# Output projection: the tokens' low parts on GpSimd, and a choice round moved into an earlier step

### What does this kernel compute?

```python
# layer 0: cat = [conv branch, window attention]; layer 1: cat = axial attention
mix = cat @ w_out                                        # 1024 -> 1024, float32
x   = layer_norm(ALPHA * x + mix, ln1_g, ln1_b)
aff = softmax(x @ moe_router)                            # 16 experts
g, idx = lax.top_k(aff.T, cap)                           # cap = 64 (prompt), 128 (sample)
# then each expert's SwiGLU on its picks, scatter-add, second layer_norm
```

### What does the change do?

The low parts of all tiles but the first are made on GpSimd, each behind the power of the norm, and signalled by a semaphore of their own; VectorE no longer makes them. GpSimd's loop is written out. The step of the second prompt tile (step 10) runs three choice rounds where it ran two, so 8 rounds run inside the projection and 8 open the experts' stage. The changes:

```diff
-SOON_ROUNDS = SAMPLE_ROUNDS - 1
+SOON_ROUNDS = SAMPLE_ROUNDS
...
+        a_low_next = c.sem("a_low_next")
...
             def _(pool):
                 pool.memset(half[:], -0.5).then_inc(const, 1)
                 pool.wait_ge(const, 1)
-                with pool.Fori(0, TILES // 2) as i:
-                    for u in range(2):
-                        t = i * 2 + u
-                        pool.wait_ge(var_ready, t + 1)
+                for t in range(TILES + 1):
+                    if t:
+                        pool.wait_ge(var_ready, t)
                         pool.tensor_tensor(mv[:, 3:4], mv[:, 2:3], half[:], ALU.pow).then_inc(rstd_ready, 1)
+                    if t + 1 < TILES:
+                        a = Tile(0, t + 1)
+                        pool.wait_ge(a_high, a.t + 1)
+                        pool.tensor_tensor(al[:, a.slot, :, :], cat[:, :, tile_rows(a.t)], ah[:, a.slot, :, :].bitcast(F32), ALU.subtract).then_inc(a_low_next, 1)
...
                     if h == 0 and blocks[0] == 0:
-                        pe.wait_ge(a_low, at.t + 1)
+                        if at.t == 0:
+                            pe.wait_ge(a_low, 1)
+                        else:
+                            pe.wait_ge(a_low_next, at.t)
                         pe.wait_ge(res_done, at.t + 1)
...
-                    if following:
-                        low(at.next())
                     if routed:
                         v.wait_ge(r_done, old.t + 1)
...
-                    rounds({GROUP_TILES[1] + 1: 1, GROUP_TILES[1] + 2: 2, GROUP_TILES[1] + 3: 2, TILES: 1}.get(at.t, 0))
+                    rounds({GROUP_TILES[1] + 1: 1, GROUP_TILES[1] + 2: 3, GROUP_TILES[1] + 3: 2, TILES: 1}.get(at.t, 0))
```

### Where does the old version spend its time?

The page is one execution under the profiler, slowest core; times in us unless marked ns, Lnnn a source line. Parts: engine busy times, 40 slices in busy tenths (PEclk is TensorE's granted clock), DMA queues, the critical chain, the costliest instruction groups (busy, mean ns, idle before and its releaser), DMA issues. The chain is left out here.

```text
span 3621.0 us, 51889 instructions
## 1 busy us (share of the span) xinstructions
PE 3283.7 (91%) x18920; PEld 2736.9 (76%) x18920; DVE 2542.6 (70%) x4003; ACT 2038.9 (56%) x2847; POOL 385.1 (11%) x333
## 2 busy tenths in 40 slices
PE   9996779599999999978987899999879999999993
PEld 7883468499999999966873466657669999999992
DVE  4988955776676766747766788875677676676765
ACT  3117942366666666643437787872256666666664
POOL 0000011101111111102210000001111111111102
PEclk9997989799999999998998999999989999999996
DMA  3001223577787877753322110004377777777864
GB/s 127 31 33 43 67 67 122 205 247 252 241 257 244 257 248 245 244 163 111 109 78 76 36 41 23 23 18 141 116 266 248 246 258 249 250 244 246 258 214 160
DMA packets 361480, 588.87 MB, mean 163 GB/s; under 512 B 18064, under 2 KB 284432, under 8 KB 359824
## 3 DMA queue, kind: packets, MB, share of 16 engines
q1 hardware_dynamic: 340112, 511.77, 42.2%
q0 software_dynamic: 14336, 50.34, 6.2%
q10 hardware_dynamic: 6912, 25.17, 1.7%
HBM read 505.44 MB, written 78.64 MB: 161 GB/s over the span
## 5 line engine op out<-in xcount | busy, mean ns | idle before, releaser
L1297 PE MATMUL h_ps<-xT,high 128*128 128x384 f32 x3584 | 1066.4, 360 | 2.7 <-DVE xT L1419 2.7
L1415 DVE TENSOR_TENSOR low<-raw,high 128x2048 fp32r<-128x2048 f32 x384 | 877.2, 2285 | 155.4 <-ACT high L1359 148.4
L1298 PE MATMUL h_ps<-xT,low 128*128 128x192 f32 x3584 | 907.2, 253 | 0.0
L1359 ACT ACTIVATE high<-raw 128x2048 fp32r<-128x2048 f32 x384 | 734.5, 1914 | 283.4 <-PE yp_ps L1330 176.2
L1298 PEld LDWEIGHTS h_ps<-xT,low 128*128 128x128 f32 x3584 | 687.2, 192 | 1.3
L1297 PEld LDWEIGHTS h_ps<-xT,high 128*128 128x128 f32 x3584 | 676.3, 189 | 5.0 <-issue 3.5
L1470 DVE TENSOR_TENSOR gate_up<-h_ps,cross 128x384 f32<-128x384 f32 x256 | 142.8, 558 | 285.8 <-ACT cross L1378 285.8
L1378 ACT ACTIVATE cross<-h_ps 128x384 f32<-128x384 f32 x256 | 125.3, 489 | 265.2 <-PE h_ps L1301 265.1
L202 DVE SCALAR_TENSOR_TENSOR cat<-glu,taps,cat 128x272 f32<-128x272 f32 (+33 forms) x480 | 256.7, 605 | 0.0
L1969 DVE TENSOR_REDUCE col<-s_ps 128x1 f32<-128x1024 f32 (+1 forms) x192 | 200.5, 1044 | 62.8 <-PE s_ps L1915 62.3
L2012 ACT ACTIVATE p<-s_ps,col 128x1024 f32<-128x1024 f32 (+1 forms) x192 | 186.3, 970 | 58.4 <-DVE col L1969 58.4
(11 more groups left out here) (264 smaller groups left out, 5901.7 us busy)
## 6 DMA issues: line engine op xcount, KB each, us to landing
raw<-moe_w_gate SPq DMA_DIRECT2D x128, 1024.0 KB, 5.4
raw<-moe_w_up SPq DMA_DIRECT2D x128, 1024.0 KB, 7.9
raw<-moe_w_down SPq DMA_DIRECT2D x128, 1024.0 KB, 6.9
rows_x<-x ACTq DMA_DIRECT2D x24, 512.0 KB, 2.6
rows_acc<-ax ACTq DMA_DIRECT2D x24, 512.0 KB, 2.8
r<-rows_acc SPq DMA_DIRECT2D x24, 512.0 KB, 5.7
rows_qT_parts<-q_turned SPq DMA_DIRECT2D x12, 1024.0 KB, 4.0
q<-rows_qT_parts SPq DMA_DIRECT2D x24, 512.0 KB, 3.8
```

The source lines that it names most:

```text
L1297: nc.tensor.matmul(ps, wh[:, n, k, :], xT[:, u, place(k), :, :].rearrange("p s n -> p (s n)"), start=(k == 0), stop=False)
L1298: nc.tensor.matmul(ps[:, 0:SLOTS], wl[:, n, k, :], xT[:, u, place(k), 0, :], start=False, stop=False)
L1359: nc.scalar.activation(split_view(high, at), piece_view(at), ACT.Copy).then_inc(high_ready, 1)
L1415: nc.vector.tensor_tensor(split_view(low, at), piece_view(at), split_view(high, at).bitcast(F32), ALU.subtract).then_inc(low_ready, 1)
```

### How fast was the old version?

| | us |
|---|---|
| median of 3 runs | 3623.01 (3619.44 to 3623.72) |
| the profiled execution, its own time | 3622.85 |
| span of its profile | 3621.0 |
| TensorE matmul busy | 3283.7 (91%) |
| VectorE busy | 2542.6 (70%) |
| ScalarE busy | 2038.9 (56%) |
| GpSimd busy | 385.1 (11%) |
| output projection, layer 0: first to last product start | 498.3 to 652.6 |
| output projection, layer 1: first to last product start | 2442.3 to 2604.1 |

### What was expected?

The prediction took both output projections to be bound by TensorE, a tile repeating after about 13.0 us. Its terms summed to -0.1 to -0.6 us for each of two layers, about -0.5 us: 3623 us, range 3618 to 3640.

### Did it help?

Run time stayed within half a per cent, up by 0.42%.

The changed kernel takes 3639.42 us (median of 5 runs, 3636.85 to 3641.23) beside 3623.72 us before (5 runs, 3619.44 to 3627.18): 1.0042 times the time before, 95% interval 1.0032 to 1.0053. It is slower by about 16 us. The profiled execution took 3641.0 us, its span is 3639.2 us.

The account below looks back on a forecast made before the run.

Parts of the forecast that it names:

- the low parts buy no time on VectorE, and that GpSimd delivers them in time: Output projections: VectorE idles, so removing its 1.22 us subtraction buys nothing; GpSimd's low part is due some 8 us after its power.
- the chain of norm, exponential and probabilities has 1.6 us of slack: Projection tile: probabilities done at 2547.95 us, transpose started at 2549.54; the change advances the probabilities only 0.1 to 0.4 us.
- The step that failed: Projection tiles: GpSimd's subtraction was taken not to block VectorE's shifted row fully, since a 20-column power left a row's 1.28 us.
- the way to end slower: Projection: subtraction blocks VectorE's shifted row, probabilities 2.3 us later, 0.7 past slack, nine tiles, two layers: about 3636 us; slower 0.38.
- the case without it: Both layers without GpSimd holding VectorE off: about -0.5 us in all, no visible change, 3623 us; within 0.2% 0.58.
- The term of the round that failed: Projection's end: third round pushes the tail 1.6 to 2.0 us; experts' chain 2.13 us shorter; sum -0.1 to -0.6 us a layer.

### Why was the prediction wrong?

The main cause of the slowdown is that GpSimd's subtraction holds VectorE's shifted row off: the row takes 3.33 us instead of 1.29. With the choice round undone and the subtraction left on GpSimd the kernel is still 13.4 us slower than before; with the subtraction moved behind the row and all else kept it is 4.9 us slower. The remaining 2 to 5 us come with the choice round that was moved from the opening of the experts' stage into the projection; alone it costs 4.1 us.

- **That the low parts buy no time on VectorE, and that GpSimd delivers them in time**: right. The subtraction takes 2.38 us on GpSimd (1.22 on VectorE), and TensorE never waits for it. Where GpSimd made them without holding the row off, a tile took 12.99 us, no less than before.
- **That the chain of norm, exponential and probabilities has 1.6 us of slack before TensorE waits for it**: right, and it set the price. The row comes 2.04 us later, the rest of the chain follows it, and TensorE waits before their transpose: 0.54 us a tile (13.53 instead of 12.99).
- **The step that failed: the wait of VectorE's row for GpSimd was put at nothing.** I described this block as the way to end slower, priced it at 0.7 us in nine tiles of two layers, 3636 us, and gave slower 0.38; the forecast stood on the case without it, 3623 us. The evidence I let decide was GpSimd's 20-column power, inside whose 4.51 us a two-operand row of VectorE kept its 1.28 us. That row does not show what a subtraction does, which reads and writes 1024 columns. The runs showed the block: the row takes 3.33 us beside the subtraction and 1.28 us ahead of it. With the same subtraction cut in four, VectorE's row is 0.4 us longer, and the four take 3.80 us. The Trainium skill, page SBUF — State Buffer, section "SBUF: two separate sides", states that a GpSimd operation that reads SBUF and a VectorE operation with two SBUF inputs lock each other out for a whole instruction. For the subtraction and the row the traces agree (3.33 us whole, 1.68 us in quarters); for the 20-column power, beside which the row kept its 1.28 us, they do not.
- **The size of that case**: the total is close to my price (13.4 us measured without the round, about 13 worked out), but its parts differ, so the agreement is in part luck. In layer 1 seven tiles lose 3.8 us together; the step of the second prompt tile, where VectorE's rounds and not the products set the pace, loses 2.05 us, since there is no slack in it. In layer 0 one step loses 1.84 us instead of 0.54, since ScalarE's table load of 1.28 us already used up the slack there. That 3639 us lies inside the stated range, 3618 to 3640, is luck as well: its top was not worked out from the round's cost.
- **The term of the round that failed**: I said that the round moved into the projection pushes its tail by 1.6 to 2.0 us a layer and that the chain that opens the experts' stage is 2.13 us shorter, in sum -0.1 to -0.6 us. The push is right at its upper end: with the round alone the stage opens 2.0 us later in layer 1, and 2.4 in layer 0, 0.4 of it lost ahead of the first tile. The return is 1.5 us in layer 0 and nothing in layer 1: with the round gone the rows of the first expert are asked for 2.16 us earlier, while the first 8 MB of weights, whose loads start with the stage, are still landing, and TensorE waits 9.70 us for them in layer 1 instead of 7.54. So TensorE's first product work in the experts' stage comes 0.9 and 2.0 us later; with the round alone the kernel takes 3627.5 us (4.1 us more, interval 0.7 to 7.2). Holding the fourth weight load back until the rows had landed brought it to 3622.9 us.
- **What stays open**: whether the whole subtraction would wait if VectorE's row started first was not varied; that GpSimd's start 0.13 us ahead decides it is read from the trace. Holding back the fourth weight load was not run on the kernel before, so what it does without the moved round is not shown. In the experts' stage TensorE starts again, after its wait for the rows, at a granted clock of 0.50 (1.2 GHz), and the clock reaches 1.00 (2.4 GHz) about 3 us later in some profiles and 8 to 11 us later in others, before and after the change alike. From TensorE's first turn to the first scatter of results it is 66.5 us in the former and 68.4 to 69.5 in the latter; this scatter of 2 to 3 us a layer in single profiles is not put down to the change. It does not explain the cost of the round: of runs with the same mean granted clock of 0.955 those with the round alone took 3627.6 us on average (3 runs) and those of the kernel before 3623.4 (15).

The kernel before had shown the two engines excluding each other, in the other direction, and I did not read it so. In the projection GpSimd's power starts 0.17 us into a two-operand row of VectorE and takes 1.52 us (layer 1).

```profile
2542.49 1.28 DVE L993 SCALAR_TENSOR_TENSOR row<-row,mv,gain 128x1024 f32<-128x1024 f32 x1
...
2542.66 1.52 POOL L903 TENSOR_TENSOR mv<-mv,minus_half 128x1 f32<-128x1 f32 x1 [11.47 <-DVE mv L992]
```

In another stage, where VectorE runs nothing beside it, a power of the same size takes 0.55 us (timeline of GpSimd, kernel before).

```profile
1707.07 0.55 POOL L1594 TENSOR_TENSOR mv<-mv,minus_half 128x1 f32<-128x1 f32 x1 [11.41 <-DVE mv L1742]
```

### What carries over to other kernels?

Here the work moved to GpSimd cost no time on a tile only where it did not keep a two-operand row of VectorE waiting for long. So look for what VectorE starts when GpSimd's last result releases it, and either place the long GpSimd instruction behind that row or cut it into short ones; both brought the tile back to 12.99 us. The row that was held off showed as a longer instruction (3.33 us), not as a wait, so compare mean durations of the unchanged lines first. Before counting on a chain that opens shorter, look at what else starts at the same opening: a transfer that is asked for earlier may only queue longer.

### What did the runs show of the hardware?

- A GpSimd subtraction of 128x1024 float32 operands takes 2.38 to 2.41 us; VectorE takes 1.22 us for the same.
- GpSimd's subtraction and VectorE's two-operand row exclude each other an instruction at a time: whole, the row takes 3.33 us; in quarters it takes 1.68 us and the four quarters 3.80 us.
- A GpSimd power that reads 20 columns did not hold such a row: VectorE's row took its 1.28 us inside the power's 4.51 us. The power is longer beside a row of VectorE, though: it takes 4.51 us in the nine cases in which a two-operand row of 1024 columns runs as it starts and 3.53 us in the three in which only rows of 128 columns do. A power of one column takes 1.52 us as such a row runs and 0.55 us without it.
- In layer 1 a gather of an expert's rows asked for while 8 MB of weights were landing at about 350 GB/s kept TensorE waiting 2.1 us longer than one asked for 2.16 us later (9.64 to 9.77 us beside 7.54). In layer 0 the waits were 8.35 to 8.80 us beside 7.72. With the last 2 MB of the 8 held back until the rows had landed they were 7.66 and 7.79 us.
